# A hybrid RG-LRU / latent-attention decoder: the first two stationary groups of each FFN down projection are prepared later

### Which function is being tuned?

```python
D_MODEL, SEQ, DEPTH, D_FF = 2048, 256, 2, 5632

def swiglu(hn, w_in, w_out):
    u = hn @ w_in
    return (jax.nn.silu(u[..., :D_FF]) * u[..., D_FF:]) @ w_out

for layer in range(DEPTH):
    ...
    h = h + swiglu(rmsnorm(h, norm_ffn[layer]), ffn_w_in[layer], ffn_w_out[layer])
```

### What does the change do?

In the last up block (`i == FB - 1`) both engines prepared group 0 of the down projection's stationary operand at unit 3 and group 1 at unit 4. Now group 0 is prepared at unit 6: on ScalarE behind `following(i, 5)`, on VectorE behind `shared_add` and `following(i, 5)` and ahead of `down_sums`. Group 1 is prepared at `n == 0` of `two_pass`: on ScalarE behind `gT_out` and ahead of the split for unit 4, on VectorE as the first thing there, which is behind `result_out` and the splits for units 2 and 3 that the last up block ends with. TensorE's program, the transfers, the waits and the operations themselves stay as they were.

```diff
@@ ScalarE, two_pass @@
                     if n == 0:
                         gT_out(FB - 1, FB * (f + 1), ps[0:2])
+                        stationary(d, 1, act_slot(1))
                     if v == DOWN_SUMS[-1]:
                         p1_out(n, half)
@@ ScalarE, last up block @@
                         if u == 0:
                             gT_out(i - 1, i + FB * f, shared[0:2])
-                        if u in (3, 4) and isinstance(i, int) and i == FB - 1:
-                            stationary(d + 1, u - 3, act_slot(u - 3))
                         if u == 6:
...
                             following(i, 5)
+                            if isinstance(i, int) and i == FB - 1:
+                                stationary(d + 1, 0, act_slot(0))
                         if u == 7:
@@ VectorE, two_pass @@
                     half, v = divmod(n, PASS_UNITS)
+                    if n == 0:
+                        stationary(1, act_slot(1), DOWN_G0[d] + 2)
                     if v == DOWN_SUMS[-1]:
@@ VectorE, last up block @@
                     for u in range(8):
-                        if u in (3, 4) and isinstance(i, int) and i == FB - 1:
-                            stationary(u - 3, act_slot(u - 3), DOWN_G0[d + 1] + u - 2)
                         if u == 6:
                             shared_add(shared, i + (SUM_BLOCKS * f - 1), i + (FB + 2) * f)
                             following(i, 5)
                             if isinstance(i, int) and i == FB - 1:
+                                stationary(0, act_slot(0), DOWN_G0[d + 1] + 1)
                                 down_sums(f, S_UNITS[0])
```

### What does the profiler show before the change?

One profiled execution on the slowest core, in us unless ns is written; L12 is line 12 of the kernel. 1 busy time (PEld: TensorE's weight loads), 2 busy tenths in 40 slices (PEclk: granted clock), 3 DMA queues, 4 the chain that ended last, 5 costly groups with the idle time before them and its releaser, 6 DMA issues.

```text
span 2011.4 us, 26260 instructions
## 1 busy us (share of the span) xinstructions
PE 1979.6 (98%) x9919; PEld 1686.7 (84%) x9919; DVE 1621.5 (81%) x1805; ACT 1129.8 (56%) x1336; POOL 88.1 (4%) x113
## 2 busy tenths in 40 slices
PE   7999999999999999999999999999999999999999
PEld 7999987888888888888897888788888888888887
DVE  6868555788988889988976885559888899899896
ACT  5478435555555556556575664455555555556563
POOL 1030200000000000000002320000000000000000
PEclk9999999999999999999999999999999999999999
DMA  7454653555555555555555434345555555555554
GB/s 276 168 190 158 231 195 105 189 204 193 191 205 198 198 200 197 191 207 191 207 188 180 126 125 168 126 172 197 196 207 191 206 188 203 195 196 200 199 199 167
DMA packets 167679, 378.21 MB, mean 188 GB/s; under 512 B 6154, under 2 KB 10516, under 8 KB 167220
## 3 DMA queue, kind: packets, MB, share of 16 engines
q1 hardware_dynamic: 167152, 376.02, 54.4%
q0 software_dynamic: 272, 1.13, 0.2%
q10 hardware_dynamic: 180, 0.05, 0.0%
HBM read 375.08 MB, written 2.10 MB: 188 GB/s over the span
## 4 chain that ended last, share of the span: by engine, by line
PE 42%; DVE 2%; issue 2%; ACT 2%; DMA 1%; POOL 1%; POOLq 0%; DVEq 0%; ACTq 0%; SPq 0%
PE bank L1764 32%; PE bank L1696 8%; PE bank L1757 0%; ACT w_hi L549 0%; PE bank L2043 0%; PE bank L2044 0%; PE bank L2028 0%; DVE raw_lo L996 0%; POOL stats L1676 0%; PE bank L2020 0%; DMA raw<-in_ffn_w_in 0%; DMA raw<-in_ffn_w_out 0%; DVE h L1026 0%; DVE w_lo L996 0%; PE bank L2030 0%
## 5 line engine op out<-in xcount | busy, mean ns | idle before, releaser
L549 ACT ACTIVATE w_hi<-raw 128x2048 fp32r<-128x2048 f32 (+2 forms) x275 | 517.5, 1885 | 361.0 <-DMA raw<-in_ffn_w_in 118.4
L1764 PE MATMUL bank<-w_hi,act_hi 128*128 128x512 f32 x1608 | 629.5, 391 | 5.2 <-DVE act_lo L1001 3.6
L1764 PE MATMUL bank<-w_hi,act_lo 128*128 128x512 f32 x1608 | 626.6, 390 | 0.0
L1764 PE MATMUL bank<-raw_lo,act_hi 128*128 128x512 f32 x1608 | 626.5, 390 | 0.0
L996 DVE TENSOR_TENSOR raw_lo<-raw,w_hi 128x2048 fp32r<-128x2048 f32 x180 | 411.6, 2290 | 134.0 <-ACT w_hi L549 131.8
L1764 PEld LDWEIGHTS bank<-w_hi,act_hi 128*128 128x128 f32 x1608 | 302.3, 188 | 70.9 <-DVE act_lo L1001 4.1
L1764 PEld LDWEIGHTS bank<-w_hi,act_lo 128*128 128x128 f32 x1608 | 302.3, 188 | 62.9
L1764 PEld LDWEIGHTS bank<-raw_lo,act_hi 128*128 128x128 f32 x1608 | 302.3, 188 | 61.3
L996 DVE TENSOR_TENSOR w_lo<-raw,w_hi 128x2048 fp32r<-128x2048 f32 (+2 forms) x95 | 208.9, 2211 | 91.2 <-ACT w_hi L549 91.0
L1056 DVE TENSOR_TENSOR raw_lo<-raw,w_hi 128x2048 fp32r<-128x2048 f32 x84 | 191.9, 2285 | 0.0
L1696 PE MATMUL bank<-w_hi,act_hi 128*128 128x512 f32 (+2 forms) x480 | 180.8, 377 | 3.1 <-DVE act_lo L1001 1.2
(11 more groups left out here) (230 smaller groups left out, 2526.0 us busy)
## 6 DMA issues: line engine op xcount, KB each, us to landing
raw<-in_ffn_w_in SPq DMA_DIRECT2D x176, 1024.0 KB, 5.2
raw<-in_ffn_w_out SPq DMA_DIRECT2D x88, 1024.0 KB, 4.9
raw<-in_lru_w_in SPq DMA_DIRECT2D x32, 1024.0 KB, 5.4
raw<-in_lru_w_out SPq DMA_DIRECT2D x16, 1024.0 KB, 5.2
raw<-in_w_o SPq DMA_DIRECT2D x16, 1024.0 KB, 5.1
raw<-in_w_ukv SPq DMA_DIRECT2D x8, 1024.0 KB, 5.3
raw<-in_w_uq SPq DMA_DIRECT2D x8, 768.0 KB, 4.6
raw<-in_w_dkv SPq DMA_DIRECT2D x8, 576.0 KB, 4.0
```

Source lines behind the costliest of these rows:

```text
L549: A.activation(flat_chunk(w_hi, s, size), flat_chunk(raw, s, size), ACT.Copy).then_inc(w_hi_done, 1)
L1764: i = T.matmul(bank[:, :], x_part, w_part, start=first and n == 0, stop=last and n == 2)
```

### How fast was the old version?

| | |
|---|---|
| median of 3 runs | 2012.0 us (2011.56 to 2013.3) |
| profiled execution, its own time | 2013.3 us |
| its span | 2011.4 us |
| TensorE matmul busy | 1979.6 us (98%) |
| TensorE weight loads busy | 1686.7 us (84%) |
| VectorE busy | 1621.5 us (81%) |
| ScalarE busy | 1129.8 us (56%) |
| GpSimd busy | 88.1 us (4%) |
| granted TensorE clock, mean | 0.999 |

### Faster or slower?

Slower: a run takes 0.62% more time than it did.

| | before | after |
|---|---|---|
| median | 2012.65 us (2011.56 to 2014.51, 6 runs) | 2025.57 us (2023.71 to 2028.65, 6 runs) |
| profiled execution: span, mean granted clock | 2011.4 us, 0.999 | 2023.0 us, 0.998 |

The ratio is 1.0062, with a 95% interval of 1.0052 to 1.0074: slower by 12.9 us. Over all 15 executions of the kernel after, its median is 2024.81 us (2023.71 to 2028.65), which is 11.8 us above the 2013.0 us of 18 executions of the kernel before. The profiled spans differ by 11.6 us. The mean granted clock was 0.995 to 0.998 in the 15 executions and 0.998 to 1.000 in the 18.

A forecast was written before the change was run, and what follows sets the result against it. TensorE sets the time where the change acts, with VectorE's order the path at the seam into the down projection; 2 x 4.6 = 9.2 us over 2012.0 gives 2021.2 us, range 2018.0 to 2023.5.

The forecast's parts named there:

- The direction and the cause of the wait: Passage from up to down projection: VectorE's order of work is the path, without slack, so slower; chance of slower 0.93.
- The size of the wait: Ahead of down unit 2: it starts at 810.5 instead of 805.86, 4.6 us later in each of two layers.
- TensorE's pause ahead of unit 0: Down unit 0: TensorE waits about 1.6 us for the first moved subtraction; this lies inside the 4.6 us.
- ScalarE was rightly left out: Ahead of down unit 2: ScalarE has copied the second group by about 806, so it is not last.
- no further wait is expected: Behind down unit 2: VectorE is 2.4 us late and TensorE 4.6, so no more waiting, and nothing regained.
- the two gaps of 0.7 us: Ahead of down unit 2: TensorE's only losses in the up and down code, each ended by VectorE's weights operation L1059.
- The rival of the forecast: Last up block: freed VectorE time pulls unit 2's weight sums ahead, 0.7 gaps vanish, 2010.5 us; faster 0.02, within 0.2% 0.05.

### Why was the prediction wrong: the wait was sized right, and what it did to TensorE's clock was left out?

**The direction and the cause of the wait were right.** The forecast was slower, by 9.2 us to 2021.2, because VectorE's order is the path at the passage from the up to the down projection: group 1's subtraction was moved behind the split of unit 3's weights, while TensorE needs it one unit earlier. That is what the trace after shows. VectorE runs L1060 for unit 2's weights at 805.88, the split for unit 3 at 806.48 for 2.28 us, and group 1's subtraction at 808.68 for 1.22 us, without a pause; TensorE starts unit 2 at 809.95, after 3.64 us without work. With that subtraction put ahead of the split and nothing else changed, the kernel took 2017.51 us, where the changed one took 2025.57 and the one before 2013.0.

**The size of the wait was right.** It was put at 4.6 us per layer and measured 4.42: unit 2 starts 22.62 us behind ScalarE's copy of the last block's shared sum, against 18.20. Of this, group 0's move carries 1.14 per layer; with it alone, and group 1 in its old place, the kernel took 2014.29 us, a ratio to before of 1.0009 [0.9999, 1.0018]. Group 1's move alone made unit 2 start 3.3 us later. TensorE's pause ahead of unit 0, forecast as 1.6 and measured as 1.52, lay inside the sum, as forecast.

**ScalarE was rightly left out.** Its copy of group 1, now behind the copy of the last transposes, was done at 805.6, and VectorE came to it at 808.68.

**The step that failed: "no further wait is expected", and so no further cost.** There was indeed no further wait. But the sum took TensorE's work behind the gap at the length that it had before, and it was longer. After 3.64 us without a matmul the granted clock fell to 0.50 (1.2 GHz) and was back at 1.00 (2.4 GHz) some three microseconds later; matmuls of 0.39 us took 0.63, and unit 2 took 5.83 us where it had taken 4.20. This is 1.63 us per layer, 3.3 in all. With the gap filled by 30 empty transposes, unit 2 began just as late and took 4.24 us, at a clock of 1.00, and the kernel took 2022.03 us. So the idle time, and not the late operands, made the slow matmuls. The Trainium skill, page "TensorE: Matmul & The Clock Gate", section "Terms", prices this as throttled time times one less the clock's share. The trace after agrees: in its single microseconds behind the restart the clock's shortfalls of 0.28, 0.50, 0.50 and 0.43 add to 1.7 us.

**The trace before held a warning.** The forecast said that TensorE loses only the two gaps of 0.7 us in the up and down code. The same view has another row for that line, two waits of 1.8 us, one at the start of each up projection:

```profile
PE bank L1764 <- DVE act_lo L1001: 3.6, 2, 1.8
```

Behind the first of them the granted clock fell to 0.50, and the shortfalls add to 1.7 us. These waits lie outside the changed code and change no term of the wait, but they showed that TensorE can run slower behind a wait.

**The main cause of the outcome**, then: the changed kernel is 12.9 us slower because TensorE starts down unit 2 later in each of the two layers, by 4.42 us, and runs it 1.63 us slower on a clock that the wait itself brought down. Twice 6.05 us is 12.1. The 0.8 us left lie within the spread of the times (2023.71 to 2028.65); over all 15 executions of the changed kernel the median is 2024.81 us, 11.8 above the 2013.0 of the kernel before. The range ended at 2023.5 and missed the median of 2025.57 by less than the clock's share of 3.3; with that term the forecast would have read 2024.5.

**The rival of the forecast did not come.** It let the VectorE time that the move frees in the last up block pull the next sums ahead. VectorE only idled longer there: 1.56 us ahead of the shared sum and 2.23 us ahead of the split before it, against 1.43 and 0.87 us in the kernel before, since that sum waits, by way of a copy on ScalarE, for TensorE's unit 6.

**What stays open** is when the clock falls and how long it stays low. With group 1 alone late, TensorE waited 4.03 us in one piece. In both layers the clock fell inside the wait and stayed low for some 5.5 us behind the restart, and unit 2 took 2.70 and 2.57 us more than before. In the changed kernel, after waits of 3.64 and 3.63 us, the clock fell only at the restart or up to 0.5 us behind it, and the same unit took 1.63 and 1.61 us more. So the kernel with one late group took 2024.14 us, nearly as much as the full change, although its wait made unit 2 start 1.1 us less late. Whether the 0.4 us of wait, the earlier pause ahead of unit 0 or something else makes this difference was not tested.

### What carries over to other kernels?

On an engine whose program order is the path, an operation belongs ahead of everything that its consumer needs later than it: moving one 1.22 us subtraction ahead of a 2.28 us split was worth 4 us per layer here. Preparing early cost nothing in the kernel before, where VectorE had idle time, TensorE did not wait and the buffers were free; so operands for the first units behind a stage change are best done before the engine's busy stretch at that change. When a change adds a wait of some microseconds on TensorE, count two terms: the wait, and slower matmuls behind it (here 1.6 to 2.7 us for each wait of 3.6 to 4.0 us).

### What did the runs show of the hardware?

- Not every added wait cost clock. Added waits of 1.5 us (ahead of unit 0 in four kernels, ahead of unit 2 in one) left the granted clock at 1.00; all four waits of 3.6 to 4.0 us brought it to 0.50. The Trainium skill, page "TensorE: Matmul & The Clock Gate", section "What's actually happening", says that the throttled state is the default and that activity releases it; the filled gap, with a clock of 1.00, agrees.
- In between, the length of the wait alone did not decide. At the start of each up projection, in code that is the same in every kernel here, all six profiles have a wait of 1.75 to 1.82 us, twelve in all. Behind three of them the clock fell to 0.50 for about three microseconds: behind 1.82 us in the kernel before, and behind 1.80 and 1.77 us in two of the experiments. Behind 1.75 us at the same place in the changed kernel, and behind 1.81 us in one of the experiments, it stayed at 1.00. The shortfalls add to 1.7 us each time, so two profiles of the same code can differ by that much. The kernel before:

```profile
322.85 0.63 PE L1764 MATMUL bank<-w_hi,act_hi 128*128 128x512 f32 x1 [1.82 <-DVE act_lo L1001]
```

```profile
324.00:325.00 1.00, 1.00 (x4) 0.71 (x4) 1.00 (x1) 0.00 (x0) 0.00 (x0) 0.50 0.00 0
```

- Empty transposes of the identity, about 0.11 us each, kept the clock at 1.00 through the wait, and cost nothing where TensorE waited in any case: unit 2 started 22.63 us behind ScalarE's copy with them and 22.62 without.
